# Shorter norm chains with PSUM operands, their results spread by transposes and placed later

### What is the reference?

```python
def rms_norm(x, g):
    xf = x.astype(jnp.float32)
    y = xf * lax.rsqrt(jnp.mean(xf * xf, axis=-1, keepdims=True) + EPS)
    return (y * g.astype(jnp.float32)).astype(x.dtype)
...
        h = rms_norm(x, g_mix[l])
        proj = h @ w_in[l]
...
        h = rms_norm(x, g_ffn[l])
        x = x + jnp.square(jax.nn.relu(h @ w_ff1[l])) @ w_ff2[l]
    return rms_norm(x, g_final)
```

### What does the change do?

The norm's intermediate values (the mean, minus half of the mean, one copy of the reciprocal, the product in the Newton step) now lie in unused columns of the PSUM bank that holds the sums, so that nearly every small VectorE operation has one PSUM operand. The Newton step is rearranged into fewer operations; where the plain mean is wanted, ScalarE reads the sums themselves and applies scale and epsilon in its root. The diagonals are gone: `spread` is four transposes whose input is one column of rstd repeated 128 times. In the layers' norms the sums and the spread stand later in TensorE's program, the gate matmuls come one unit later and the pool matmuls one unit later; in the feed-forward parts and the other projections the spread stands some chunks later. Where two spreads follow each other, both are released at once.

```diff
+        def mean_at(bank, cols):
+            return ps[bank][:, 128:128 + cols]
+
+        def half_at(bank, cols):
+            return ps[bank][:, 160:160 + cols]
+
+        def recip_at(bank, cols):
+            return ps[bank][:, 192:192 + cols]
+
+        def newton_at(bank, cols):
+            return ps[bank][:, 224:224 + cols]
...
-            def root(e):
-
-                def of(cols):
-                    act.wait_ge(tok_mean, e + 1)
-                    nc.scalar.activation(tok_sqrt[:, 0:cols], tok_ms[:, 0:cols], ACT.Sqrt).then_inc(tok_root, 1)
-                return of
+            def root_of_sums(e, sums, n):
+
+                act.wait_ge(tok_mean, e + 1)
+                nc.scalar.activation(tok_sqrt[:, 0:sums.shape[1]], sums, ACT.Sqrt, bias=eps,
+                                     scale=1.0 / n).then_inc(tok_root, 1)
+
+            def root_of_mean(e, mean, bias=0.0):
+
+                act.wait_ge(tok_mean, e + 1)
+                nc.scalar.activation(tok_sqrt[:, 0:mean.shape[1]], mean, ACT.Sqrt, bias=bias).then_inc(tok_root, 1)
...
-                root(4 * l)(QB)
+                root_of_sums(4 * l, ps[4][:, 0:QB], D)
...
-                root(4 * l + 1)(QB)
+                root_of_mean(4 * l + 1, mean_at(4, QB))
...
-            def spread(e, bank=5):
-
-                pe.wait_ge(diag_ready, e + 1)
-                nc.tensor.matmul(ps[bank][:], ones[:], ss[:], start=True, stop=True).then_inc(spread_done, 1)
+            def spread(e, bank=5, at=0):
+
+                pe.wait_ge(tok_rstd, e + 1)
+                for b in range(QB):
+                    mm = nc.tensor.transpose(ps[bank][:, b * P:(b + 1) * P],
+                                             tok_r[:, at + b:at + b + 1].to_broadcast([P, P]), ident[:])
+                mm.then_inc(spread_done, 1)
...
-                unit(u0 + 1, 1, *x_in, midway=(3, lambda: spread(e)))
-                unit(u0 + 2, 2, *x_in)
+                unit(u0 + 1, 1, *x_in)
+                unit(u0 + 2, 2, *x_in, midway=(1, lambda: spread(e)))
...
-                norm_sums(2 * l)
-                unit(u + 2, 2, a_hi, a_lo, midway=(5, lambda: spread(4 * l)))
-                unit(u + 3, 3, a_hi, a_lo)
+                unit(u + 2, 2, a_hi, a_lo, midway=(4, lambda: norm_sums(2 * l)))
+                unit(u + 3, 3, a_hi, a_lo, midway=(3, lambda: spread(4 * l)))
+                unit(u + 4, 0, a_hi, a_lo)
                 pe.wait_ge(conv_ready, 2 * (l + 1))
                 for t in range(2):
                     for n, at in enumerate((LP_LA, LP_LX)):
                         mm = nc.tensor.matmul(ps[4 + 2 * t + n][:], lp[:, at + t * P:at + (t + 1) * P], u_conv[:, t, :],
                                               start=True, stop=True)
                 mm.then_inc(lru_gates, 1)
-                unit(u + 4, 0, a_hi, a_lo)
                 unit(u + 5, 1, a_hi, a_lo)
+                unit(u + 6, 2, a_hi, a_lo)
                 pe.wait_ge(lru_sig, 4 * (l + 1))
                 pe.wait_ge(mix_ready, 2 * (l + 1))
                 for t in range(2):
                     mm = nc.tensor.matmul(ps[6 + t][:], lp[:, LP_POOL + t * P:LP_POOL + (t + 1) * P],
                                           u_pool[:, t, POOL_PAD:], start=True, stop=True)
                 mm.then_inc(pool_done, 1)
-                unit(u + 6, 2, a_hi, a_lo)
                 pe.wait_ge(lat_sq, 5 * l + 2)
                 token_sums((sq[:, 0, :], sq[:, 1, :]), 4, QB).then_inc(tok_sum, 1)
-                unit(u + 7, 3, a_hi, a_lo, midway=(4, lambda: spread(4 * l + 1)))
+                unit(u + 7, 3, a_hi, a_lo, midway=(6, lambda: spread(4 * l + 1)))
...
-            unit(u + 2, 2, a_hi, a_lo, midway=(3, lambda: spread(8)))
-            unit(u + 3, 3, a_hi, a_lo)
+            unit(u + 2, 2, a_hi, a_lo)
+            unit(u + 3, 3, a_hi, a_lo, midway=(1, lambda: spread(8, 5, 2 * QB)))
             unit(u + 4, 0, a_hi, a_lo)
-            unit(u + 5, 1, a_hi, a_lo, midway=(3, lambda: spread(9, 6)))
+            unit(u + 5, 1, a_hi, a_lo, midway=(3, lambda: spread(9, 6, QB)))
...
-            unit(u + 1, 1, b_hi, b_lo, midway=(3, lambda: spread(17)))
+            unit(u + 1, 1, b_hi, b_lo, midway=(5, lambda: spread(17)))
...
-            def root(e, sums, n, out, also=None, eps=EPS):
-
-                c = sums.shape[1]
-                ms, r, t = tok_ms[:, 0:c], tok_t[:, 0:c], tok_sqrt[:, 0:c]
+            def root(e, bank, at, cols, n, out, plus=None, times=None):
+
+                sums, mean, half = ps[bank][:, at:at + cols], mean_at(bank, cols), half_at(bank, cols)
+                r, t = tok_t[:, 0:cols], tok_sqrt[:, 0:cols]
+                square, step = tok_ms[:, 0:cols], newton_at(bank, cols)
                 dve.wait_ge(tok_sum, e + 1)
-                nc.vector.tensor_scalar(ms, sums, 1.0 / n, eps, ALU.mult, ALU.add)
-                settle()
-                if also:
-                    also(ms)
-                settle().then_inc(tok_mean, 1)
+                if plus is not None:
+                    nc.vector.scalar_tensor_tensor(mean, sums, 1.0 / n, plus, ALU.mult, ALU.add)
+                    settle()
+                    nc.vector.tensor_scalar(half, mean, -0.5, None, ALU.mult).then_inc(tok_mean, 1)
+                elif times is not None:
+                    for c in range(0, cols, QB):
+                        nc.vector.scalar_tensor_tensor(mean[:, c:c + QB], sums[:, c:c + QB], 1.0 / n, times,
+                                                       ALU.mult, ALU.mult)
+                    settle()
+                    nc.vector.tensor_scalar(half, mean, -0.5, -0.5 * EPS, ALU.mult, ALU.add).then_inc(tok_mean, 1)
+                else:
+                    nc.vector.tensor_scalar(half, sums, -0.5 / n, -0.5 * EPS, ALU.mult, ALU.add).then_inc(tok_mean, 1)
                 dve.wait_ge(tok_root, e + 1)
                 nc.vector.reciprocal(r, t)
-                settle()
-                nc.vector.tensor_tensor(t, r, r, ALU.mult)
-                settle()
-                nc.vector.tensor_tensor(t, t, ms, ALU.mult)
-                settle()
-                nc.vector.tensor_scalar(t, t, -0.5, 1.5, ALU.mult, ALU.add)
-                settle()
-                nc.vector.tensor_tensor(out, r, t, ALU.mult)
-                settle()
-
-            def diagonals(r):
-
-                for b in range(QB):
-                    nc.vector.tensor_scalar(ss[:, b * P:(b + 1) * P], ident[:], r[:, b:b + 1], None, ALU.mult)
-                settle().then_inc(diag_ready, 1)
-
-            def norm_root(e, also=None):
-
-                r = tok_r[:, 0:QB]
-                root(e, ps[4][:, 0:QB], D, r, also)
-                diagonals(r)
+                nc.vector.reciprocal(recip_at(bank, cols), t)
+                settle()
+                nc.vector.tensor_tensor(square, recip_at(bank, cols), r, ALU.mult)
+                settle()
+                nc.vector.tensor_tensor(step, half, square, ALU.mult)
+                settle()
+                nc.vector.scalar_tensor_tensor(out, step, 1.5, r, ALU.add, ALU.mult)
+
+            def norm_root(e, keep_eps=False):
+
+                root(e, 4, 0, QB, D, tok_r[:, 0:QB])
+                settle().then_inc(tok_rstd, 1)
+                if keep_eps:
+                    nc.vector.tensor_scalar(eps_ms, half_at(4, QB), -2.0 * EPS, None, ALU.mult)
                 take_rstd(e)
...
-                def latent_eps(ms):
-                    nc.vector.tensor_tensor(ms, ms, eps_ms, ALU.add)
-                    settle()
-
                 def latents(e, lat, width, at, gain, n0, tiles):
-                    r = tok_r[:, 0:QB]
-                    root(e, ps[4][:, at:at + QB], width, r, latent_eps, 0.0)
-                    diagonals(r)
+                    root(e, 4, at, QB, width, tok_r[:, 0:QB], plus=eps_ms)
+                    settle().then_inc(tok_rstd, 1)
...
-            root(8, ps[4][:, 0:QB], D, r_fin)
-
-            def renormed(ms):
-
-                for _ in range(2):
-                    nc.vector.tensor_tensor(ms, ms, r_fin, ALU.mult)
-                    settle()
-                nc.vector.tensor_scalar(ms, ms, EPS, None, ALU.add)
-                settle()
-
-            root(9, ps[6][:, 0:QB], D, r_in, renormed, 0.0)
+            root(8, 4, 0, QB, D, r_fin)
+            settle()
+            nc.vector.tensor_tensor(r2tok, r_fin, r_fin, ALU.mult)
+            settle()
+            root(9, 6, 0, QB, D, r_in, times=r2tok)
+            settle()
             nc.vector.tensor_tensor(r_in, r_in, r_fin, ALU.mult)
-            settle()
-            diagonals(r_in)
+            settle().then_inc(tok_rstd, 2)
...
-                    root(18, ps[6][:, 0:KV_HEADS * QB], HD, r_k, scaled_ms, 0.0)
-                    diagonals(r_k[:, 0:QB])
+                    root(18, 6, 0, KV_HEADS * QB, HD, r_k, times=r2tok)
+                    settle().then_inc(tok_rstd, 2)
                 if n == 2:
                     k_norm(k_n_o, 0, 18, None)
```

(55 more changed lines are left out.)

### What did one profiled run look like?

How to read it: one execution, slowest core, us unless ns; L and a number is a source line. 1 busy time by engine, 2 the same in 40 slices (tenths; PEclk the granted TensorE clock), 3 DMA queues, 4 the chain that set the end, 5 groups by cost and what they waited for, 6 DMA issues and landing times.

```text
span 2863.3 us, 39616 instructions
## 1 busy us (share of the span) xinstructions
PE 2766.7 (97%) x12556; PEld 2236.1 (78%) x12556; DVE 1072.2 (37%) x2021; ACT 1068.3 (37%) x1565; POOL 1066.6 (37%) x448
## 2 busy tenths in 40 slices
PE   6999999999999999999999999899999989999999
PEld 4778878888766888888887668688888876888887
DVE  7653241211467223311137352753111376521111
ACT  5454432333346434332242222443322424533222
POOL 3314444444431344444443224134444431244444
PEclk9999999999999999999999999999999999999999
DMA  3202223222211222222225122112222220122232
GB/s 138 74 23 94 96 88 107 99 95 95 100 60 36 81 95 96 96 93 98 95 95 117 60 71 89 47 59 96 95 95 95 95 81 30 50 94 91 96 101 103
DMA packets 70583, 245.01 MB, mean 86 GB/s; under 512 B 7999, under 2 KB 9407, under 8 KB 70496
## 3 DMA queue, kind: packets, MB, share of 16 engines
q1 hardware_dynamic: 66176, 237.01, 24.8%
q10 hardware_dynamic: 4320, 6.89, 1.1%
HBM read 239.67 MB, written 4.19 MB: 85 GB/s over the span
## 4 chain that ended last, share of the span: by engine, by line
PE 88%; DVE 4%; DVEq 3%; issue 2%; ACT 1%; PEld 1%; DMA 0%; PEldq 0%; ACTq 0%; POOL 0%; SPq 0%; POOLq 0%
PE ps L693 26%; PE ps L694 26%; PE ps L695 26%; PE ps L801 3%; DVEq L1031 2%; PE ps L774 2%; PE ps L787 1%; PE ps L725 1%; PE ps L965 1%; PE ps L737 1%; PE ps L956 0%; PEldq L868 0%; PEld ps L693 0%; PEld ps L695 0%; DVE u_conv L1291 0%
## 5 line engine op out<-in xcount | busy, mean ns | idle before, releaser
L329 POOL TENSOR_TENSOR w_lo<-w_raw,w_hi 128x1024 fp32r<-128x1024 f32 x444 | 1066.4, 2402 | 1796.2 <-ACT w_hi L341 1781.7
L693 PE MATMUL ps<-a_hi,w_hi 128*128 128x512 f32 x1984 | 787.2, 397 | 11.3 <-DVE a_lo L1042 10.2
L694 PE MATMUL ps<-a_lo,w_hi 128*128 128x512 f32 x1984 | 776.8, 392 | 0.0
L695 PE MATMUL ps<-a_hi,w_lo 128*128 128x512 f32 x1984 | 776.4, 391 | 0.0
L341 ACT ACTIVATE w_hi<-w_raw 128x1024 fp32r<-128x1024 f32 x444 | 467.6, 1054 | 511.8 <-PE ps L695 484.1
L693 PE MATMUL ps<-b_hi,w_hi 128*128 128x512 f32 x1376 | 545.9, 397 | 9.2 <-DVE x L1184 8.1
L695 PE MATMUL ps<-b_hi,w_lo 128*128 128x512 f32 x1376 | 537.2, 390 | 0.0
L694 PE MATMUL ps<-b_lo,w_hi 128*128 128x512 f32 x1376 | 537.0, 390 | 0.0
L693 PEld LDWEIGHTS ps<-a_hi,w_hi 128*128 128x128 f32 x1984 | 375.6, 189 | 95.7 <-DVE a_lo L1042 10.2
L694 PEld LDWEIGHTS ps<-a_lo,w_hi 128*128 128x128 f32 x1984 | 375.5, 189 | 81.2 <-issue 4.4
L695 PEld LDWEIGHTS ps<-a_hi,w_lo 128*128 128x128 f32 x1984 | 375.3, 189 | 79.2
(11 more groups left out here) (255 smaller groups left out, 2282.0 us busy)
## 6 DMA issues: line engine op xcount, KB each, us to landing
w_raw<-in_w SPq DMA_DIRECT2D x444, 512.0 KB, 3.3
x<-in_x SPq DMA_DIRECT2D x4, 512.0 KB, 7.4
bias_rows<-bias_row ACTq DMA_DIRECT2D x1, 2048.0 KB
out_t<-x SPq DMA_DIRECT2D x8, 256.0 KB, 4.3
bias<-bias_rows ACTq DMA_DIRECT2D x1, 1536.0 KB, 7.0
lp<-in_lp ACTq DMA_DIRECT2D x2, 407.5 KB, 3.2
kt_tab<-in_kt_tab ACTq DMA_DIRECT2D x2, 256.0 KB, 3.2
diff<-in_diff ACTq DMA_DIRECT2D x1, 448.0 KB
```

What stands on the lines that cost most here:

```text
L329: nc.gpsimd.tensor_tensor(w_lo[:, j, :], w_raw[:, j, :], w_hi[:, j, :].bitcast(F32), ALU.subtract).then_inc(lo_ready, 1)
L693: nc.tensor.matmul(out, w_h, hi, start=first, stop=False)
L694: nc.tensor.matmul(out, w_h, lo, start=False, stop=False)
L695: return nc.tensor.matmul(out, w_l, hi, start=False, stop=last)
```

### What were the times without the change?

| what | value |
|---|---|
| time, median of three executions | 2865.59 us (2864.74 to 2868.92) |
| span of the profiled execution, first to last instruction | 2863.3 us |
| mean granted TensorE clock | 0.988 |
| TensorE busy | 2766.7 us, 97% |
| VectorE busy | 1072.2 us, 37% |
| ScalarE busy | 1068.3 us, 37% |
| GpSimd busy | 1066.6 us, 37% |
| DMA | 245.01 MB, mean 86 GB/s |

### What was expected?

TensorE, busy 97% of the span, was taken to bound the kernel. Terms of 5 + 13 + 6 + 4 + 1 = 29 us, less 3 us, gave 2839.5 us, with a range of 2828 to 2852 us.

### Faster or slower?

The kernel now needs 1.2% less time.

The changed kernel takes 2829.84 us (median of four runs, 2828.07 to 2831.51) against 2865.16 us before: 35.3 us less, a ratio of 0.988 with a 95% interval of 0.9866 to 0.9894. The time lies inside the predicted range, above its lower end by 2 us; the gain was forecast as 26 us.

What follows compares the result with a forecast made beforehand.

Steps and rivals of the forecast that it cites:

- The transposes save 0.2 us a spread, 4 us in all: At all 21 spreads: four transposes at a pitch near 0.2 us replace two matmuls in 1.12 us, saving 4 us.
- The later place hides the four feed-forward waits of 1.3 us, 5 us: At the feed-forward norms: the spread's later place in TensorE's program hides four waits of 1.3 us, winning 5 us.
- In the first two layers waits move rather than vanish; VectorE's stretch counts; 13 us: Layers 0 and 1, rstd copy to latent norm: VectorE works nearly without pause; its stretch's start and length give 13 us.
- The odd layer gains 6 us: Odd layer's longest wait, 9.0 us: dropping diagonals gives 5 us, less 1.4 for later spread, plus about 2 for clock.
- Smaller waits in retention give perhaps 1 us: In retention: smaller waits of TensorE go, winning perhaps 1 us.
- Take off 3 us for chance in GpSimd's timing: Whole kernel: VectorE's stalls fall where GpSimd happens to be, so 3 us were taken off the 29 us sum.
- The opposite case, new waits of 5 us in front of the latent spread: Latent spread, both layers: new 5 us waits open and only feed-forward waits go, giving about 2871 us; no chance stated.

### Why was the prediction right, and which of its terms was mis-sized?

The changed kernel took 2829.84 us; 2839.5 was forecast, with a range of 2828 to 2852. The main cause of the 35.3 us is the new form of the spread: four transposes of a repeated column in place of four diagonal matrices made on VectorE and a matmul of ones by them. The kernel before with this part alone took 2835.54 us instead of 2865.43, a gain of 29.9 us; the kernel after with only this part undone took 2859.23 us, a loss of 29.4 us. It pays twice. Making the diagonals without reading them cost 16.5 us, time of VectorE in stretches where TensorE waits for it. Reading them by the fp32 matmul of ones cost a further 12.9 us by the medians, of which 9 us are the spreads' own time.

The short chain with PSUM operands adds less: the kernel with it, the new spread and the old order took 2823.75 us against 2835.54 with the new spread alone. These 11.8 us are an upper figure: two of the four executions behind the 2823.75 had a mean granted clock of 0.995, and the other two (2827.12 and 2829.64 us at 0.992 and 0.991) are 6 to 8 us below the 2835.54 (0.992 in all four). The later place adds nothing that could be measured: alone it won 2.7 us (ratio 0.9991, 0.9981 to 1.0), and without it the changed kernel was no slower (2823.75 us against 2829.84, in overlapping intervals).

By the two profiled executions the 36.0 us between their spans are 17.0 us less idle time of TensorE, 6.7 us less time lost at the lower clock level, and 12.3 us of the rest, most of it the 21 spreads' own time. The forecast had 25 us for the waits, 2 of the clock among them, and 4 for the spreads, less 3. So it had the mechanism, but the waits gave less than it said, and the clock and the spreads more. That the total came near is in part because these errors cancel.

Point by point:

- *The transposes save 0.2 us a spread, 4 us in all.* This is the term that was mis-sized. From the start of a spread to that of the second matmul behind it there are 1.09 us with the ones matmul (1.19 where the spread had waited) and 0.67 with the transposes: 0.42 to 0.52 us a spread, 9 to 11 us for 21. The prediction took the pitch of a transpose as about 0.2 us, but the trace before already had a stretch in which twelve of them took 1.52 us, about 0.11 us each. It also compared the spreads from first start to last end, and not by when TensorE comes free. Less the 0.227 us in which an fp32r matmul of 512 columns follows the one before, a spread holds TensorE for 0.87 us with the ones matmul and for 0.44 with the transposes. If the fp32 matmul passes four times, it needs 0.91 us, by this estimate. The Trainium skill, "FP8 and Floating Point Precision", section "TensorE Precision Notes", says that a true fp32 matmul makes four passes through the array; the 0.87 us agrees. "TensorE: Matmul & The Clock Gate" of the Trainium skill, section "Terms", lists a transpose mode as four times faster for fp32; the four transposes held TensorE for 0.44 us where one pass over their 512 columns would be 0.23 by the same estimate, and no run here has an fp32 transpose without that mode.
- *The later place hides the four feed-forward waits of 1.3 us, 5 us.* They went, but the later place was not needed for it: with the old order put back they were gone too, and with the new spread alone as well. Of a feed-forward part's gain of 2.0 us, 1.3 is the wait, which was the diagonals' time (2.99 us beside a GpSimd operation), and most of the rest the matmul. Either part alone removes the wait, so it can be credited once.
- *In the first two layers waits move rather than vanish; VectorE's stretch counts; 13 us.* Right in mechanism and, in sum, in size: 8.4 us in each, of which three spreads a layer make about 1.5. The pool matmuls still wait 3.2 us in both layers. The start of layer 0's stretch came 2.8 us earlier instead of the 5 us forecast, since the later sums take back part; its length fell by 4.2 us instead of 2.5. In layer 1 the later place did eat the earlier start (0.2 us, counted from the layer's norm sums), but the length fell by 3.9 us, and 2.4 us came from the clock, which the term did not have.
- *The odd layer gains 6 us.* It gained 6.2 us, but not in these parts: 5.5 us are the wait at its head norm, which fell from 9.0 to 3.5 us when four diagonals of 5.01 us went. Neither the 1.4 us taken off for the later spread nor the 2 us added for the clock are seen in this stretch.
- *Smaller waits in retention give perhaps 1 us.* From retention to window attention the kernel gained 5.3 us, and only 0.1 us of it was idle time: 1.7 us are the clock and the rest six spreads' own time. The reason given was wrong; the gain belongs to the term of the transposes.
- *Take off 3 us for chance in GpSimd's timing.* There was nothing to take off. Whether GpSimd is at work then is chance, but whether an operation is held follows from its operands, and none in the 21 new chains was.
- *The opposite case, new waits of 5 us in front of the latent spread.* They came at the latent sums instead, and small: 4.4 us in both layers together. VectorE reached the latent norm sooner than feared: in layer 0 the chain, now without diagonals, took 3.8 us from its first operation to the one that uses the spread, where it had been 5.7.

The stretch with the twelve transposes, in the timeline of PE of the kernel before:

```profile
114.00 1.52 PE L718 MATMUL ps<-ident,probs 128*128 128x128 f32 x12
```

What the clock costs is seen behind the 6.41 us wait of layer 0 in the kernel before. From 36.85 to 41.70 us the granted clock was 0.50, the lower level (1.2 GHz), and matmuls followed each other in 0.43 us; from 42.40 to 47.00 it was 1.00 (2.4 GHz), and they did in 0.23:

```profile
39.15 0.63 PE L694 MATMUL ps<-a_lo,w_hi 128*128 128x512 f32 x1
39.58 0.63 PE L695 MATMUL ps<-a_hi,w_lo 128*128 128x512 f32 x1
...
42.56 0.39 PE L694 MATMUL ps<-a_lo,w_hi 128*128 128x512 f32 x1
42.79 0.40 PE L695 MATMUL ps<-a_hi,w_lo 128*128 128x512 f32 x1
```

In the kernel after layer 0 has no such wait, and from 28 to 40 us the granted clock was 1.00.

What made the operations long is seen in pairs of rows. In the kernel before, by the timeline of DVE, the diagonals of the last feed-forward norm run from 2514.49 and end 0.28 us after the GpSimd operation that started during them:

```profile
2514.49 2.99 DVE L1082 TENSOR_SCALAR ss<-ident,small 128x128 f32<-128x128 f32 x4
```

GpSimd's own row there, the second of these; the first stands beside the odd layer's diagonals:

```profile
2330.99 4.72 POOL L329 TENSOR_TENSOR w_lo<-w_raw,w_hi 128x1024 fp32r<-128x1024 f32 x2 [12.28 <-ACT w_hi L341]
...
2514.80 2.40 POOL L329 TENSOR_TENSOR w_lo<-w_raw,w_hi 128x1024 fp32r<-128x1024 f32 x1 [6.48 <-ACT w_hi L341]
```

So a diagonal is held until GpSimd's 2.40 us are over. In the odd layer four diagonals took 5.01 us, from 2331.17 on, beside two GpSimd operations that took 4.72. Putting the chain's values from PSUM back into SBUF brought seven such stalls of 1.15 to 2.34 us, and with PSUM operands there was none in 21 chains. The Trainium skill, "SBUF — State Buffer", section "Who interferes with whom", states it as a rule: a VectorE instruction with two SBUF inputs contends with a GpSimd instruction that reads SBUF, one in a two-port mode, which a scalar operation from SBUF to SBUF can be, contends for a shared port pair that is held for the whole instruction, and one with at most one SBUF input outside those modes does not. The rows here agree: what was held were scalar operations from SBUF to SBUF and operations with two SBUF inputs, and what had one input in PSUM was not.

What stays open: how much of the chain's share is its shorter form and how much its operands (in the new order the operands alone made 3 us, within the runs' spread), whether the old order is better than the new by more than chance, and which of the waits that went gave the clock back.

### What carries over to other kernels?

When a wait stands at a short dependent chain, shorten what the chain makes before moving the consumer: moving it hides a wait only where the other engine doesn't bound the stretch, and delays all that follows. A broadcast along partitions needs no diagonal matrices; transposing a column repeated 128 times gives it at 0.42 to 0.52 us less TensorE time than an fp32 matmul of 512 columns, and without the VectorE time of the diagonals, which was the larger part here (16.5 us of 29.4). Beside a busy GpSimd, give every small VectorE operation on the path one operand in PSUM. And compare the time at the lower clock level when two kernels differ by a few us: here executions of one kernel differed by up to 10 us with it.

### What did the runs show of the hardware?

- An operation of VectorE on 128 x 4 values, 0.16 us by itself, took 2.29 us when its operands lay in SBUF and GpSimd was busy with operations of 2.4 us. Four diagonals, 0.87 us without GpSimd, took 2.99 us beside one of its operations, 5.01 beside two and 7.3 beside three.
- Reciprocals from SBUF to SBUF were never held: 21 before and 21 after took at most 0.35 us, among them some with GpSimd busy.
- A stationary operand that repeats one column 128 times loads as fast as an ordinary one: 137 ns median, against 139 to 141 ns for the other transposes.
- Four fp32 transposes of 128 columns hold TensorE for 0.44 us, an fp32 matmul of 512 columns for 0.87, by when the second matmul behind starts; an fp32r matmul of 512 columns takes 0.227.
- Executions of one kernel with a mean granted clock of 0.995 took 2820 us, and with 0.991 to 0.992 they took 2827 to 2830.
